# The first projections of a decoder trunk layer: half pieces, an earlier order of values, and a bias kept reversed

**Profile.** One profiled execution on the slowest core, in us unless ns is written; L12 is line 12 of the kernel. 1 busy time (PEld: TensorE's weight loads), 2 busy tenths in 40 slices (PEclk: granted clock), 3 DMA queues, 4 the chain that ended last, 5 costly groups with the idle time before them and its releaser, 6 DMA issues.

```text
span 1215.5 us, 15230 instructions
## 1 busy us (share of the span) xinstructions
PE 1115.1 (92%) x6085; PEld 582.0 (48%) x6085; DVE 377.9 (31%) x656; ACT 266.2 (22%) x406; POOL 4.5 (0%) x10
## 2 busy tenths in 40 slices
PE   6999999999999988988988888888888899988886
PEld 6999899995443333333333333333333333333332
DVE  6657654563231221212121212122222222221213
ACT  5334575443111111111111111111111111111112
POOL 0000000000000000000000000000000000000000
PEclk8999999999999999999999999999999999999999
DMA  7994444679999999999999999999999999999994
GB/s 260 349 307 140 139 157 152 230 267 347 422 426 424 428 424 426 428 425 427 426 426 426 426 427 425 425 427 426 426 427 425 412 427 426 426 426 426 426 426 191
DMA packets 74931, 452.08 MB, mean 372 GB/s; under 512 B 5090, under 2 KB 36183, under 8 KB 42007
## 3 DMA queue, kind: packets, MB, share of 16 engines
q1 hardware_dynamic: 74080, 449.79, 90.9%
q0 software_dynamic: 560, 1.74, 0.4%
q10 hardware_dynamic: 263, 0.15, 0.1%
HBM read 450.60 MB, written 1.06 MB: 372 GB/s over the span
## 4 chain that ended last, share of the span: by engine, by line
DMA 50%; PE 44%; DVE 3%; SPq 1%; issue 1%; ACT 0%; DVEq 0%; ACTq 0%
DMA dring<-in_w_down_dram 41%; PE bank L1047 19%; PE bank L1321 10%; DMA ring<-in_w_gu_dram 9%; PE bank L1359 9%; SPq L344 1%; DVE region_r L995 1%; DVE region_r L998 1%; DVE region_r L991 1%; PE bank L1343 1%; DVE region_r L992 1%; PE bank L1268 1%; PE bank L1239 0%; PE bank L1114 0%; PE bank L1054 0%
## 5 line engine op out<-in xcount | busy, mean ns | idle before, releaser
L1321 PE MATMUL bank<-ring,region_x 128*64 128x512 f32 x2048 | 449.6, 594 | 14.5 <-DMA ring<-in_w_gu_dram 14.5
L1359 PE MATMUL bank<-dring,region_r 128*64 128x512 f32 x1024 | 241.2, 607 | 55.6 <-DMA dring<-in_w_down_dram 54.7
L1321 PEld LDWEIGHTS bank<-ring,region_x 128*64 128x64 f32 x2048 | 143.0, 137 | 300.7 <-issue 273.6
L1359 PEld LDWEIGHTS bank<-dring,region_r 128*64 128x64 f32 x1024 | 67.9, 138 | 214.8 <-DMA dring<-in_w_down_dram 109.6
L991 DVE TENSOR_SCALAR region_r<-bank 128x512 f32<-128x512 f32 x32 | 22.1, 692 | 374.5 <-PE bank L1321 374.5
L1009 DVE SCALAR_TENSOR_TENSOR y_parts<-bank,region_r,y_parts 64x512 fp32r<-64x512 f32 x32 | 23.8, 744 | 338.4 <-ACT y_parts L615 338.4
L606 ACT ACTIVATE region_r<-region_r 128x512 f32<-128x512 f32 x32 | 20.1, 630 | 434.4 <-DVE region_r L991 434.4
L1047 PE MATMUL bank<-hT_high,w_high 128*128 128x256 f32 x384 | 110.8, 289 | 0.0
L1047 PE MATMUL bank<-hT_low,w_high 128*128 128x256 f32 x384 | 108.6, 283 | 0.0
L1047 PE MATMUL bank<-hT_high,w_low 128*128 128x256 f32 x384 | 108.6, 283 | 0.0
L680 DVE TENSOR_TENSOR w_low<-ring,w_high 128x2048 fp32r<-128x2048 f32 x39 | 89.3, 2290 | 57.0 <-ACT w_high L462 57.0
(11 more groups left out here) (234 smaller groups left out, 902.2 us busy)
## 6 DMA issues: line engine op xcount, KB each, us to landing
ring<-in_w_gu_dram SPq DMA_DIRECT2D x127, 2048.0 KB, 29.7
dring<-in_w_down_dram SPq DMA_DIRECT2D x128, 1024.0 KB, 27.2
ring<-in_w_in_dram SPq DMA_DIRECT2D x26, 1024.0 KB, 11.0
ring<-in_w_mem_kv_dram SPq DMA_DIRECT2D x4, 1024.0 KB, 12.8
ring<-in_w_out_dram SPq DMA_DIRECT2D x4, 1024.0 KB, 4.9
ring<-in_w_br_conv_dram SPq DMA_DIRECT2D x2, 1024.0 KB, 7.2
ring<-in_w_br_att_dram SPq DMA_DIRECT2D x2, 1024.0 KB, 5.0
ring<-in_w_br_xatt_dram SPq DMA_DIRECT2D x2, 1024.0 KB, 5.3
```

The source lines that it names most:

```text
L1321: last = mm(ps[64 * half:64 * half + 64, :], xg[u // 2][:, c, 64 * (u % 2):64 * (u % 2) + 64], ring[:, slot0 + c, k * F + half * 512:k * F ...
L1359: last = mm(y_ps[64 * half:64 * half + 64, :], lhsT, dring[:, c // 2, at:at + 512], start=(c == 0), stop=(c == KC - 1))
```

**Starting point.**

| | before |
|---|---|
| time, median of 3 runs | 1216.11 us (1215.98 to 1216.58) |
| profiled execution: time, span | 1217.3 us, 1215.5 us |
| PE busy | 1115.1 us (92%) |
| DVE busy | 377.9 us (31%) |
| ACT busy | 266.2 us (22%) |
| chain that ended last | DMA 50%, PE 44%, DVE 3% |
| PE busy from 6.00 to 14.36 us | 4.39 us |
| PE busy from 14.36 to 226 us | 211.64 us, all of it |
| HBM traffic, 300 to 600 us | 425 GB/s, DMA share 1.01 |

**Computes.**

```python
h = rmsnorm(x, norm_mix_g)
qa, ka, va, cb, cc, cu, qx, glog = split(h @ w_in)          # w_in: 1024 x 6656
mem_n = rmsnorm(mem, norm_mem_g)
kv = mem_n @ w_mem_kv                                        # 1024 x 1024: keys | values
k, v = kv[..., :512], kv[..., 512:]
# attention A: s_own = q k^T / 8 + rel_table[t5_bucket(q_pos - k_pos)], keys ahead of the query masked
# attention X: softmax(qx k^T) v over the memory tokens
x = x + sum_i(sigmoid(g_i) * branch_i) @ w_out
x = x + moe_ffn(rmsnorm(x))     # 32 experts, top 4 of them, every expert's weights are read
```

**Modification.**

- The pieces of `w_mem_kv` are taken in another order: the values (columns 512 to 1023) are projections 0 and 1, the keys 2 and 3.
- The first piece is loaded, and split into high and low, in two halves; the first projection multiplies each half as its parts come, in the order high x high, low x high, high x low, and VectorE and ScalarE interleave the halves with the parts of `mem`.
- The identity is loaded first on the sync queue; pieces 1 and 2 are loaded ahead of `x`. The wait for the bias ahead of piece 4 is gone.
- The squares of `mem` are summed on VectorE, behind the low part of piece 1, and no longer on ScalarE; VectorE's eviction of projection 0 and the low part of piece 2 come behind them.
- The transposes of `x`, and VectorE's and ScalarE's work on them, stand one step later, behind projection 2 in place of 1.
- TensorE multiplies ones by ones 7 times ahead of its first transpose and 4 times behind the transposes of `mem`.
- The row of the bias is stored the other way round, so that the read back has the right partitions and reversed keys; VectorE reads it with a step of -1. The four matmuls with the reversed identity, their four copies and the load of that identity are gone.

```diff
-PROJ = ([("w_mem_kv", 256 * j) for j in range(4)]
+PROJ = ([("w_mem_kv", 256 * j) for j in (2, 3, 0, 1)]
...
-        dist = 2 * P - 1 - i
+        dist = i - (P - 1)
...
-    bias = region_r[:, 0:2048].rearrange("p (h k) -> p h k", h=ATT_H)
+    bias = region_r[:, 0:2048].rearrange("p (h k) -> p h k", h=ATT_H)[:, :, ::-1]
...
+        sp.dma_start(consts[:, 0:P], a["consts"][:, 0:P]).then_inc(ident_in, 16)
...
-            if p == 1:
+        for t, landed in enumerate((first_half_in, piece_in[mixer_slot(0)])):
+            sp.dma_start(first[:, 4 * t:4 * t + 4, :], first_src[:, 4 * t:4 * t + 4, :]).then_inc(landed, 16)
+        p = 1
+        for name, col in PROJ[1:]:
+            if p == 3:
                 for t in range(TT):
                     sp.dma_start(x_nat[:, t, :], a["x"][0, t * P:(t + 1) * P, :]).then_inc(x_in[t], 16)
-                sp.dma_start(flip, a["consts"][:, C_KEPT:]).then_inc(flip_in, 16)
...
-            if p == 4:
-                sp.wait_ge(bias_in, 16)
... (ScalarE)
+        act_high_part(0, memT, memT_high)
+        act_high_part(1, memT, memT_high)
+        act.wait_ge(first_half_in, 16)
+        w_high_half_part(0, w_high_half)
+        act_high_part(2, memT, memT_high)
+        act.wait_ge(piece_in[mixer_slot(0)], 16)
+        w_high_half_part(1, w_high_ready)
+        act_high_part(3, memT, memT_high)
+        w_high_part(1)
+        w_high_part(2)
         root(0)
-        w_high_part(1)
+        for t in range(TT):
+            act.wait_ge(x_in[t], 16)
+            square_sums(x_nat, squares1, 1, t)
         act.wait_ge(sq_done, TT)
...
         for p in range(N_PROJ):
-            if p == 1:
+            if p == 2:
                 for u in range(4):
                     act_high_part(4 + u, hT, hT_high)
... (VectorE)
+        first_gain(0)
+        first_gain(1)
+        act_low_part(0, memT, memT_high, memT_low)
+        act_low_part(1, memT, memT_high, memT_low)
+        first_gain(2)
+        w_low_half_part(0, w_high_half, w_low_half)
+        first_gain(3)
+        w_low_half_part(1, w_high_ready, w_low_ready)
+        act_low_part(2, memT, memT_high, memT_low)
+        act_low_part(3, memT, memT_high, memT_low)
+        w_low_part(1)
+        for t in range(TT):
+            dve.wait_ge(mem_in[t], 16)
+            link(dve.scalar_tensor_tensor(region_r[:, 0:1024], mem_nat[:, t, :], 1.0, mem_nat[:, t, :], ALU.mult, ALU.mult,
+                                          accum_out=norm[:, 0, t:t + 1]))
         rstd(0)
...
+        projection(0)
+        w_low_part(2)
+        dve.wait_ge(ident_in, 16)
+        for t in range(TT):
+            dve.tensor_scalar(rstd_diag[:, t, :], ident, norm[:, 0, 6 + t:7 + t], None, ALU.mult).then_inc(diag_ready, 1)
+        rstd(1)
+        dve.wait_ge(dist_done, 1)
+        dve.tensor_copy(bias_of_dist, bank[3][0:ATT_H, 0:TOEP]).then_inc(dist_sb, 1)
         for p in range(N_PROJ):
             heads_before(p - FIRST_HEAD)
-            projection(p)
+            if p:
+                projection(p)
...
-            if p == 1:
+            if p == 2:
                 for u in range(4):
                     dve.wait_ge(hT_done, 4 + u + 1)
                     with_gain(bank[4 + u], g_mix, hT, u % 2, u // 2, gained)
...
             w_low_part(p + 3)
-            if p in (3, 4):
-                for j in range(2 * (p - 3), 2 * (p - 2)):
-                    dve.wait_ge(bias_flipped, j + 1)
-                    dve.tensor_copy(bias[:, 2 * j:2 * j + 2, :], ...).then_inc(bias_sb, 1)
... (TensorE)
+        pe.wait_ge(ones_ready, 1)
+        for _ in range(7):
+            mm(bank[3][:, 0:P], all_ones, all_ones, start=True, stop=True)
         pe.wait_ge(ident_in, 16)
         pe.wait_ge(rows_in, 16)
         transpose(bank[2][:, 0:60], rows, ident[0:60, 0:60]).then_inc(cols_done, 1)
         for u in range(4):
             pe.wait_ge(mem_in[u // 2], 16)
             transposed(mem_nat, u, bank[4 + u], hT_done)
+            if u == 3:
+                for _ in range(4):
+                    mm(bank[3][:, 0:P], all_ones, all_ones, start=True, stop=True)
+
+        def first_projection():
+            high, low = [...]
+            for k in range(2):
+                dst, cut = bank[0][:, k * 256:k * 256 + 256], slice(k * P, k * P + P)
+                for half in range(2):
+                    cs = range(4 * half, 4 * half + 4)
+                    if k == 0:
+                        pe.wait_ge((w_high_half, w_high_ready)[half], 1)
+                    pe.wait_ge(act_high, 2 * k + half + 1)
+                    for c in cs:
+                        mm(dst, memT_high[:, c, cut], high[:, c, :], start=(c == 0), stop=False)
+                    pe.wait_ge(hT_parts, 2 * k + half + 1)
+                    for c in cs:
+                        mm(dst, memT_low[:, c, cut], high[:, c, :], start=False, stop=False)
+                    if k == 0:
+                        pe.wait_ge((w_low_half, w_low_ready)[half], 1)
+                    for c in cs:
+                        last = mm(dst, memT_high[:, c, cut], low[:, c, :], start=False, stop=(c == KC - 1))
+            last.then_inc(pieces_used, 1)
...
         for p in range(N_PROJ):
             if p == 4:
                 pe.wait_ge(hT_parts, 8)
-            projection(p)
-            if p == 0:
-                pe.wait_ge(ones_ready, 1)
+            if p:
+                projection(p)
+            if p == 2:
                 pe.wait_ge(cols_sb, 1)
                 pe.wait_ge(diag_ready, TT)
                 mm(bank[2][:, 0:256], all_ones, rstd_diag..., start=True, stop=True).then_inc(rstd_row_done, 1)
-            if p == 1:
                 pe.wait_ge(gained, 4)
                 for u in range(4):
                     pe.wait_ge(normed, u // 2 + 1)
                     transposed(x_nat, u, bank[4 + u], hT_done)
-            if p in (3, 4):
-                ...
-                    mm(bank[2 + j % 2][:, :], flip, bias[:, 2 * j:2 * j + 2, :]..., start=True, stop=True).then_inc(bias_flipped, 1)
```

More of the change, by code:

```diff
@@ L84, in shape_constants @@
 def shape_constants():
-    c = np.zeros((P, C_KEPT + P), np.float32)
+    c = np.zeros((P, C_KEPT), np.float32)
     r = np.arange(P)
@@ L93, in shape_constants @@
     c[:, C_PICK:C_KEPT] = (r[:, None] % E) == (np.arange(STEPS + 1)[None] % E)
-    c[:, C_KEPT:] = np.eye(P)[::-1]
     hot = np.zeros((BUCKETS + 1, TOEP), np.float32)
@@ L203, in build @@
     all_ones = ring[:, 12, 512:640]
-    squares = ring[:, 15, :].rearrange("p (t d) -> p t d", t=TT)
-    bias = region_r[:, 0:2048].rearrange("p (h k) -> p h k", h=ATT_H)
+    squares1 = region_r[:, 2048:4096].rearrange("p (t d) -> p t d", t=TT)
+    bias = region_r[:, 0:2048].rearrange("p (h k) -> p h k", h=ATT_H)[:, :, ::-1]
     v_att = region_r[:, 2048:3072].rearrange("p (t c) -> p t c", t=TT)
@@ L211, in build @@
     vx = ring[:, 12, 1024:2048].rearrange("p (t c) -> p t c", t=TT)
-    flip = region_r[:, 3072:3072 + P]
     sig = [region_r[:, 5128 + 512 * n:5640 + 512 * n] for n in range(2)]
@@ L262, in build @@
     ident_in, consts_in = sem("ident_in"), sem("consts_in")
-    w_high_half, w_low_half = sem("w_high_half"), sem("w_low_half")
+    first_half_in, w_high_half, w_low_half = sem("first_half_in"), sem("w_high_half"), sem("w_low_half")
     ones_ready, diag_ready, rstd_row_done, rstd_row_sb = sem("ones_ready"), sem("diag_ready"), sem("rstd_row_done"), sem("rstd_row_sb")
@@ L266, in build @@
     mem_in = [sem(f"mem_in{t}") for t in range(TT)]
-    table_in, flip_in, rows_in, bias_in, scratch_out = sem("table_in"), sem("flip_in"), sem("rows_in"), sem("bias_in"), sem("scratch_out")
+    table_in, rows_in, bias_in, scratch_out = sem("table_in"), sem("rows_in"), sem("bias_in"), sem("scratch_out")
     x_again_in, b_gu_in, b_down_in, router_in = sem("x_again_in"), sem("b_gu_in"), sem("b_down_in"), sem("router_in")
@@ L273, in build @@
     pieces_used, downs_used = sem("pieces_used"), sem("downs_used")
-    cols_done, dist_done, bias_flipped = sem("cols_done"), sem("dist_done"), sem("bias_flipped")
+    cols_done, dist_done = sem("cols_done"), sem("dist_done")
     hT_done, scores_done = sem("hT_done"), sem("scores_done")
@@ L288, in build @@
     cols_sb, dist_sb, mean_done, normed = sem("cols_sb"), sem("dist_sb"), sem("mean_done"), sem("normed")
-    bias_sb = sem("bias_sb")
     proj_sb, att_scores_read, top_ready = sem("proj_sb"), sem("att_scores_read"), sem("top_ready")
@@ L315, in mixer_piece @@
             sp.dma_start(ring[:, q, :].rearrange("p (c n) -> p c n", c=chunks), src).then_inc(piece_in[q], 16)
+        sp.dma_start(consts[:, 0:P], a["consts"][:, 0:P]).then_inc(ident_in, 16)
+        first = ring[:, mixer_slot(0), :].rearrange("p (c n) -> p c n", c=KC)
+        first_src = a["w_mem_kv"][0, :, PROJ[0][1]:PROJ[0][1] + 256].rearrange("(c p) n -> p c n", p=P)
         for t in range(TT):
             sp.dma_start(mem_nat[:, t, :], a["mem"][0, t * P:(t + 1) * P, :]).then_inc(mem_in[t], 16)
-        p = 0
```

(74 more changed lines are left out.)

**Forecast.** The prediction took TensorE as the bound before, VectorE's order after: 2.2 us from projection 4's start plus 1.72 from the second flips, 3.9 us, 1216.1 - 3.9 = 1212.2; with possible clock loss 1212.5 us, range 1209.2 to 1215.2.

**Outcome.** New time over old: 0.9968, so close to no change.

| | before | after |
|---|---|---|
| time, median of 12 | 1216.68 us (1214.92 to 1218.53) | 1213.11 us (1210.75 to 1215.18) |
| ratio | | 0.9968, 95% interval 0.9960 to 0.9975 |
| profiled execution: time, span | 1217.3 us, 1215.5 us | 1214.0 us, 1212.2 us |

What follows compares the result with a forecast made beforehand.

Steps and rivals of the forecast that it cites:

- The four flips are 3.44 us of TensorE's path: On TensorE, four flips of two matmul passes each leave the path: 2 x 1.72 = 3.44 us.
- The first projection starts at 10.6 us: At TensorE's start, the first projection begins once half a piece is high, at 10.6 us in place of 14.36.
- The ones give back up to 2.5 us of slow clock: In the first projection (8.24 us, later ones 5.75), ones keep TensorE at work and may return up to 2.5 us.
- Flips, start and clock together would be 7 to 9 us: On TensorE's path, flips gone, earlier first projection and warmer clock would together give 7 to 9 us, not all expected.
- VectorE's order becomes the limit, and projection 4 starts at 41.6 us: Ahead of projection 4, VectorE's chain sets the start: 41.6 us in place of 43.76, TensorE waiting some 3 us.
- A clock that falls in the new wait could take back about 2 us: At TensorE's wait ahead of projection 4, a falling clock could take back about 2 us; forecast moved from 1212.2 to 1212.5.
- The strongest way to the other side: VectorE's chain ends 3 us later, the clock falls in the longer wait (2.5 us): 1217.7 us; slower was given 0.04.

**Why the forecast of the time held, and which of its steps did not.**

The measured ratio is 0.9968, some 3.9 us; 3.6 us were forecast. The main cause of the outcome: behind the change, the first projection of x (projection 4) starts when VectorE and ScalarE have split x, at 40.04 us in place of 43.76, and not when TensorE is free. That chain begins with the load of the second weight piece (piece 1), which ended at 13.01 us; in the run with all four flips put back as plain work it ended at 12.23 us, and x was split 0.8 us earlier. Of 5.7 us that TensorE was early at projection 1 (17.33 in place of 23.04 us), and of the first two flips that it was spared, only 3.72 us were left there; the second two flips add 1.72 us; and the 336 matmuls (seven projections) from there to the first score product take 42.06 us, where before they took 85.78 - 43.76 - 1.72 = 40.30 us, so 1.76 us go back. 1.49 of those are the slow clock behind the wait (the same 336 took 40.56 to 40.58 us in the four other kernels in which projection 4 waited for x and the clock stayed full); the other 0.27 us show in all of these four too. 3.72 + 1.72 - 1.76 = 3.68 us, which is the shift of the first score product and of the first expert's product alike.

- *The four flips are 3.44 us of TensorE's path.* True of the kernel before: with the bias kept reversed and nothing else changed, the time was 1213.31 us, ratio 0.9971. In the changed kernel only the second pair is worth its time, and the forecast had counted only that one: with the first pair put back as plain work the ratio was 0.9957, with all four 0.9972, where 0.9982 and 0.9996 were to be expected if the work itself were the gain. So either part of the change, the flips gone or the new order with the flips' work left in it, is worth some 3.4 us alone, and both together hardly more than one. The 0.9971, the 0.9972 and the 0.9968 lie within one another's intervals.
- *The first projection starts at 10.6 us.* It started at 9.63 us, when ScalarE had rounded the first half; ScalarE had begun that at 8.52 us, when the half's load had landed. The transposes of `mem` ran ahead of that, from 5.12 us in place of 6.24, as the identity and the rows of gains had landed earlier.
- *The ones give back up to 2.5 us of slow clock.* They gave back 1.46 us where they stand: the first projection ran at the full clock, and without them half of it ran slow and projection 1 started 1.46 us later. At the end they were worth nothing: without them projection 4 started at 40.02 us all the same, and the ratio was 0.9965. By the trace they cost 1.5 us at the first score product, though the times do not show it (1212.51 us without them, 1213.11 with them): they lengthen TensorE's wait ahead of projection 4 from 1.54 to 2.42 us, and only behind the longer wait did the clock fall. The prediction had the limit on VectorE, but not this.
- *Flips, start and clock together would be 7 to 9 us.* The terms add up to more: 3.44 us, 3.76 (14.36 - 10.6) and up to 2.5 make 7.2 to 9.7 us. The forecast did not rest on this sum.
- *VectorE's order becomes the limit, and projection 4 starts at 41.6 us.* The mechanism was right, the size 1.56 us too late. The end of the low part of piece 1 was put at 17.6 us and came at 17.3; that of piece 2 at 24.3 and came at 23.4; the gains of x at 36.3 and came at 34.73. The excess grew step by step; a low part was charged with 2.29 us, its busy time, but holds the chain for 2.20, since the next operation starts before it ends. Of the 1.56 us, 0.3 stood at the low part of piece 1, 0.5 came between it and that of piece 2, and 0.7 between there and the gains; which terms in between were too large was not separated further. That this chain sets the time is shown by one instruction moved on ScalarE: with piece 3 rounded ahead of the scaling of x, and TensorE's work the same, projection 4 started at 37.72 us and the kernel took 1209.01 us, ratio 0.9941.
- *A clock that falls in the new wait could take back about 2 us.* It did, by 1.49 us: the granted clock was 0.50 (1.2 GHz) from 40.60 to 43.90 us, and projection 4 took some 7.5 us in place of 5.75. The prediction had put only 0.3 us of it into its number. With two matmuls of the flips' size put into the wait, TensorE idled 0.70 us there, the window of projection 4 (39.93 to 45.70 us) shows clock 1.00, and the first score product came 1.60 us earlier. So the forecast was close by luck, because two wrong sizes nearly cancelled: a start put 1.56 us too late, and 1.76 us lost behind it, 1.49 of them to the clock, counted as 0.3.
- *The strongest way to the other side: the chain ends 3 us later than added up, and the clock falls (2.5 us).* The chain ended 1.56 us earlier than added up; the clock did fall, and took 1.49 us.

The Trainium skill, "TensorE: Matmul & The Clock Gate", section "Part 1: The HAM clock gate", says that the slow level is the resting state and that activity releases it, at 1.2 and 2.4 GHz. The trace agrees on the levels and on the release: in projection 4 matmuls of 256 columns came every 0.21 us in the slow stretch behind the wait, and every 0.12 us from 44 us on. The fall itself came 0.56 us after TensorE was back at work.

Not settled is whether the clock falls in every execution behind a wait of 2.42 us; one execution of the changed kernel was profiled, and the intervals of the timed runs with and without the slow stretch overlap.

**What to carry to other kernels.**

When TensorE is relieved ahead of a join, ask what reaches the join next: here the change itself had put the split of x one step further back on VectorE, behind one more low part, and 2.4 us of TensorE's head start of 5.7 us became waiting. Time won on an engine that will wait was worth nothing here (the first two flips, the warm clock that the ones brought), and moving one instruction on the chain that the join waits for (piece 3 rounded ahead of the scaling of x) brought another 3.80 us at the first score product, as much as the whole change (3.68 us). A wait of TensorE is priced with what its clock does behind it, read from the granted clock and the spacing of matmuls in the stretch that follows.

**What the hardware showed that was not expected.**

- An idle stretch of 2.42 us on TensorE was followed by 0.56 us of matmuls at a granted clock of 1.00 and then 3.30 us at 0.50, which cost 1.49 us; behind idle stretches of 1.54, 1.08, 0.71 and 0.70 us at the same place, in four other kernels, the clock stayed at 1.00. Each kernel was profiled once.
- With the ones taken out, the granted clock reads 1.00 in the stretch from 9.95 to 14.90 us, while four matmuls came every 0.85 us there and every 0.48 us a little later. The spacing is the surer witness. The Trainium skill, "TensorE: Matmul & The Clock Gate", section "Seeing it yourself", warns that trace events of the clock were seen to be unreliable; this stretch agrees.
- The identity (64 KB) landed 2.2 us after its issue at the head of the sync queue, where it had taken 4.1 us on ScalarE's queue beside the loads of `mem`, and the rows of gains (30 KB) 2.1 us in place of 4.6. Which of the moves did that was not tried.
